# First modulation chunks reordered by halves of the features around the first projection chunk

**Profiler page.** One profiled execution on the slowest core, in us unless ns is written; L12 is line 12 of the kernel. 1 busy time (PEld: TensorE's weight loads), 2 busy tenths in 40 slices (PEclk: granted clock), 3 DMA queues, 4 the chain that ended last, 5 costly groups with the idle time before them and its releaser, 6 DMA issues.

```text
span 2166.6 us, 27371 instructions
## 1 busy us (share of the span) xinstructions
PE 1996.9 (92%) x11623; PEld 1279.9 (59%) x11623; DVE 447.2 (21%) x1088; ACT 385.0 (18%) x819; POOL 126.8 (6%) x104
## 2 busy tenths in 40 slices
PE   4999996799999999987998999889989899999995
PEld 2554546787555578754586553548635356858582
DVE  2440116411000000137424110111002011111131
ACT  2221211302000000244312110211103121212120
POOL 0000123200000000000001000110010101010201
PEclk7999997899999999998797999999999999999998
DMA  9564411022654552211044556997569988989894
GB/s 333 188 243 155 155 44 54 1 78 78 200 189 155 163 166 80 96 63 48 1 135 163 197 193 208 323 379 249 211 215 379 355 298 286 355 288 352 293 366 161
DMA packets 232510, 427.53 MB, mean 197 GB/s; under 512 B 16030, under 2 KB 87165, under 8 KB 232062
## 3 DMA queue, kind: packets, MB, share of 16 engines
q1 hardware_dynamic: 219086, 412.50, 54.7%
q0 software_dynamic: 10208, 12.09, 1.6%
q10 hardware_dynamic: 3088, 1.06, 0.2%
HBM read 427.52 MB, written 25.85 MB: 209 GB/s over the span
## 4 chain that ended last, share of the span: by engine, by line
PE 69%; DVE 4%; DMA 3%; issue 2%; another core or an unknown queue 1%; ACT 1%; SPq 0%; POOL 0%; POOLq 0%; DVEq 0%; ACTq 0%
PE bank L910 22%; PE bank L1008 13%; PE bank L684 11%; PE bank L505 7%; PE bank L702 5%; PE bank L935 2%; DMA ring<-in_moe_w_gate_dram 2%; PE bank L443 1%; PE bank L475 1%; PE bank L774 1%; PE bank L773 1%; PE bank L749 1%; PE bank L738 1%; DMA ring<-in_moe_w_down_dram 1%
## 5 line engine op out<-in xcount | busy, mean ns | idle before, releaser
L910 PE MATMUL bank<-ring,HTXN 128*32 128x384 f32 (+3 forms) x4352 | 423.5, 399 | 34.6 <-issue 18.4
L910 PEld LDWEIGHTS bank<-ring,HTXN 128*32 128x32 f32 (+2 forms) x4352 | 294.2, 123 | 156.3 <-issue 125.4
L1089 ACT ACTIVATE arena<-bank 128x512 f32<-128x512 f32 (+2 forms) x328 | 152.0, 528 | 556.0 <-PE bank L1008 199.7
L1008 PE MATMUL bank<-ring,arena 128*96 128x512 f32 (+2 forms) x640 | 229.8, 599 | 5.4 <-DMA ring<-in_moe_w_down_dram 5.4
L684 PE MATMUL bank<-HTXN,ring 128*128 128x384 f32 x704 | 231.7, 490 | 2.7 <-DVE HTXN L1436 2.7
L505 PE MATMUL bank<-ring,HTXN 128*128 128x512 f32 (+4 forms) x624 | 197.0, 477 | 3.7 <-DVE HTXN L1436 2.7
L684 PEld LDWEIGHTS bank<-HTXN,ring 128*128 128x128 f32 x704 | 133.6, 191 | 94.8 <-issue 5.5
L1882 DVE TENSOR_TENSOR arena<-arena,bank 128x512 f32<-128x512 f32 x120 | 76.7, 683 | 511.1 <-PE bank L910 475.3
L505 PEld LDWEIGHTS bank<-ring,HTXN 128*128 128x128 f32 x624 | 114.8, 191 | 81.8 <-issue 71.8
L1008 PEld LDWEIGHTS bank<-ring,arena 128*96 128x96 f32 (+2 forms) x640 | 79.9, 157 | 138.4 <-issue 124.6
L1364 ACT ACTIVATE arena<-bank 128x512 f32<-128x512 f32 x120 | 65.0, 599 | 395.6 <-PE bank L910 385.1
(11 more groups left out here) (280 smaller groups left out, 1469.2 us busy)
## 6 DMA issues: line engine op xcount, KB each, us to landing
ring<-in_moe_w_gate_dram SPq DMA_DIRECT2D x64, 1024.0 KB, 6.7
ring<-in_moe_w_up_dram SPq DMA_DIRECT2D x64, 1024.0 KB, 6.4
ring<-in_moe_w_down_dram SPq DMA_DIRECT2D x64, 1024.0 KB, 7.4
ring<-in_w_mod_dram SPq DMA_DIRECT2D x24, 2048.0 KB, 12.4
arena<-in_moe_w_gate_dram SPq DMA_DIRECT2D x24, 1024.0 KB
arena<-in_moe_w_up_dram SPq DMA_DIRECT2D x24, 1024.0 KB
arena<-in_moe_w_down_dram SPq DMA_DIRECT2D x24, 1024.0 KB
ring<-in_w_in_dram SPq DMA_DIRECT2D x10, 2048.0 KB, 9.0
```

The lines of the kernel that those rows point to most:

```text
L910: last = mm(bank[row:row + rows_, col:col + cn], xe[:, i, k, at:at + rows_], wt[:, c0:c0 + cn], start=(k == 0 and col == 0), stop=(k == KT ...
L1008: last = mm(out, act_of(f, i, w), wt[:, f % 2, 512 * h:512 * h + 512], start=(f == 0), stop=(f == FT - 1))
L1089: return act_fn(out, in_, ACT.Copy)
```

**Starting point.**

- median of 3 runs: 2171.1 us (2166.95 to 2175.86)
- the profiled execution, own time: 2168.39 us
- its span in the trace: 2166.6 us
- TensorE matmul busy: 1996.9 us, 92% of the span
- VectorE / ScalarE busy: 447.2 us (21%) / 385.0 us (18%)
- mean granted TensorE clock: 0.956 of full speed
- read from HBM: 427.52 MB, 209 GB/s over the span

**Reference program.**

```python
silu_ctx = jax.nn.silu(c_ctx)
silu_c = jax.nn.silu(c)
...
mp = jnp.split(silu_ctx @ w_mod[i] + b_mod[i], N_MOD, axis=-1)
ms = jnp.split((silu_c @ w_mod[i] + b_mod[i])[:, None, :], N_MOD, axis=-1)
hp = modulate(xp, mp[0], mp[1])      # rms_norm(x) * (1 + scale) + shift
hs = modulate(xs, ms[0], ms[1])
...
z, xbc, dt_raw, u, v = jnp.split(h @ w_in, [i1, i2, i3, i4], axis=-1)
xbc = jax.nn.silu(centred_dwconv(xbc, conv_w, conv_b))
```

**Patch.** The order of chunks becomes mod 0, mod 2, xbc 0, mod 1, mod 3, xbc 1, mod 4, xbc 2, mod 5, xbc 3, mod 6, mod 7; it was mod 0 to 3, xbc 0, mod 4, xbc 1, mod 5, xbc 2, mod 6, xbc 3, mod 7. `HT` is made in two halves of the features: half 0 needs mod 0 and 2 only, and both ScalarE (tiles 0 and 2) and VectorE (tile 1) produce it. The four output blocks of xbc 0 are begun with the first four of their eight matmuls; amid them stand the rows and columns of mod 1 and 3 and the transposes of half 1; then the four blocks are finished. The mod chunk behind xbc 0 is moved back by one place, so that two of them stand behind xbc 3. The tables and the eight small parameter loads are issued from ScalarE's queue in place of SyncE's, and ScalarE's nine other small loads are issued behind its last modulation. Two more ring loads are issued ahead of the load of `w_sp`.

```diff
@@ -264,6 +264,7 @@
...
         xn_ready, x_updated, mod_ready, sv_ready = sems("xn_ready", "x_updated", "mod_ready", "sv_ready")
+        mod_half, = sems("mod_half")
         raw_zero, conv_done, cv_ready, vn_ready = sems("raw_zero", "conv_done", "cv_ready", "vn_ready")
@@ -281,6 +282,7 @@
         MOD_WITH = {"v": 8, "u": 10}
+        MOD_ORDER = [[0, 2, 1] + list(range(3, 12)), list(range(12))]
         def kmaj(w):
@@ -308,10 +310,11 @@
...
         for j in range(4):
-            mod_chunk(0, j)
-        for j in range(4):
+            for first in ((0, 2) if j == 0 else ()):
+                mod_chunk(0, first)
             chunk(("xbc", j), (0, win[:, :, D + 512 * j:D + 512 * j + 512]))
-            mod_chunk(0, 4 + j)
+            for behind in ((1, 3), (4,), (5,), (6, 7))[j]:
+                mod_chunk(0, behind)
         V0 = D + 2048 + 32 + D
@@ -415,10 +418,10 @@
...
-            def fill(label):
-
-                b = turn[0] % BANKS
-                turn[0] += 1
+            def fill(label, bank=None):
+
+                b = turn[0] % BANKS if bank is None else bank
+                turn[0] += bank is None
                 fills[b] += 1
@@ -463,25 +466,26 @@
...
-            def mod_rows(layer, j):
+            def mod_rows(layer, j, at=None):
...
                 w = part(label, KT, 512)
-                bank, full = fill(("mr", layer, j))
+                bank, full = fill(("mr", layer, j), at)
                 for k in range(KT):
...
-            def mod_columns(layer, j):
+            def mod_columns(layer, j, at=None):
                 pe.wait_ge(*drained(("mr", layer, j)))
-                bank, full = fill(("mc", layer, j))
+                bank, full = fill(("mc", layer, j), at)
+                side = MOD_ORDER[layer].index(j) % 2
                 for m in range(4):
-                    last = mm(bank[:, 2 * m:2 * m + 2], mrow[:, j % 2, m * P:(m + 1) * P], pick, start=True, stop=True)
+                    last = mm(bank[:, 2 * m:2 * m + 2], mrow[:, side, m * P:(m + 1) * P], pick, start=True, stop=True)
                 last.then_inc(full, 1)
@@ -507,32 +511,61 @@
...
             pe.wait_ge(sv_ready, 1)
+            def first_rows(half):
+                for t in range(NT):
+                    pe.wait_ge(xn_ready, t + 1)
+                    blocks(("nt", 0, t, half), [XN[:, t, (4 * half + k) * P:(4 * half + k + 1) * P] for k in range(4)])
+
             mod_rows(0, 0)
-            for j in range(4):
-                if j + 1 < 4:
-                    mod_rows(0, j + 1)
-                mod_columns(0, j)
-            to_feature_major(0)
-            ht_ready(0)
+            mod_columns(0, 0)
+            mod_rows(0, 2)
+            first_rows(0)
+            mod_columns(0, 2)
+            for t in range(NT):
+                pe.wait_ge(*drained(("nt", 0, t, 0)))
+            landed(("xbc", 0))
+            w = part(("xbc", 0), KT, 512)
+            begun = [fill(("xbc", m, "p")) for m in range(4)]
+            spare = turn[0] % BANKS
+            turn[0] += 1
+
+            def begin(m):
+                for k in range(4):
+                    mm(begun[m][0][:, 0:TOK], w[:, k, m * P:(m + 1) * P], HT[:, k, :], start=(k == 0), stop=False)
+
+            begin(0)
+            begin(1)
+            mod_rows(0, 1, spare)
+            begin(2)
+            mod_columns(0, 1, spare)
+            mod_rows(0, 3, spare)
+            first_rows(1)
+            begin(3)
+            mod_columns(0, 3, spare)
...
                 w = part(label, KT, 512)
+                for t in range(NT if j == 0 else 0):
+                    pe.wait_ge(*drained(("nt", 0, t, 1)))
                 for m in range(4):
-                    bank, full = fill(("xbc", 4 * j + m, "p"))
-                    for k in range(KT):
+                    bank, full = begun[m] if j == 0 else fill(("xbc", 4 * j + m, "p"))
+                    for k in range(4 if j == 0 else 0, KT):
                         last = mm(bank[:, 0:TOK], w[:, k, m * P:(m + 1) * P], HT[:, k, :], start=(k == 0), stop=(k == KT - 1))
...
-                mod_rows(0, 4 + j)
                 if j > 0:
-                    mod_columns(0, 3 + j)
-                else:
+                    mod_rows(0, 3 + j)
+                if j > 1:
+                    mod_columns(0, 2 + j)
+                if j == 0:
                     pe.wait_ge(wsp_loaded, 16)
                     blocks("wsp", [praw[:, 2 + g, :] for g in range(SGRP)])
+            mod_rows(0, 7)
+            mod_columns(0, 6)
             pe.wait_ge(small_loaded, 16 * 9)
@@ -1111,9 +1144,10 @@
...
             def mod_row(layer, j):
-                if j >= 2:
-                    act.wait_ge(*filled(("mc", layer, j - 2)))
-                evacuate(("mr", layer, j), [(mrow[:, j % 2, :], bank_of(("mr", layer, j))[:, :])])
+                n = MOD_ORDER[layer].index(j)
+                if n >= 2:
+                    act.wait_ge(*filled(("mc", layer, MOD_ORDER[layer][n - 2])))
+                evacuate(("mr", layer, j), [(mrow[:, n % 2, :], bank_of(("mr", layer, j))[:, :])])
@@ -1121,14 +1155,14 @@
...
-            def modulated(n, layer, i):
-
-                for t in range(NT):
+            def modulated(n, layer, i, tiles=range(NT), half=0):
+
+                for t in tiles:
                     s = 0 if t == 0 else 1
-                    label = ("nt", n, t, 0)
+                    label = ("nt", n, t, half)
                     act.wait_ge(*filled(label))
-                    for k in range(4):
-                        last = act_fn(HT[:, k, t * P:(t + 1) * P], bank_of(label)[:, k * P:(k + 1) * P], ACT.Identity,
+                    for k in range(4 * half, 4 * half + 4):
+                        last = act_fn(HT[:, k, t * P:(t + 1) * P], bank_of(label)[:, (k % 4) * P:(k % 4 + 1) * P], ACT.Identity,
                                       bias=modT[:, layer, i * KT + k, s:s + 1], scale=modT[:, layer, (i + 1) * KT + k, s:s + 1])
@@ -1138,24 +1172,34 @@
...
+            act.dma_start(CST[:, :], const_dram).then_inc(const_loaded, 16)
+            act.dma_start(praw[0:8, 0, :], c_ctx.rearrange("(k p) -> k p", p=P)).then_inc(prow_loaded, 16)
+            act.dma_start(praw[8:16, 0, :], c[0].rearrange("(k p) -> k p", p=P)).then_inc(prow_loaded, 16)
+            act.dma_start(praw[16:112, 0, :], b_mod.rearrange("l (m p) -> (l m) p", p=P)).then_inc(prow_loaded, 16)
+            act.dma_start(praw[0:80, 1, :], conv_w[0].rearrange("i (c p) -> (i c) p", p=P)).then_inc(prow_loaded, 16)
+            act.dma_start(praw[80:96, 1, :], conv_b[0].rearrange("(c p) -> c p", p=P)).then_inc(prow_loaded, 16)
+            act.dma_start(praw[96:104, 1, :], ssd_norm[0].rearrange("(c p) -> c p", p=P)).then_inc(prow_loaded, 16)
+            act.dma_start(praw[104:108, 1, :], b_sp[0]).then_inc(prow_loaded, 16)
+            act.dma_start(praw[108:111, 1, :], q_a_norm[0].rearrange("(c p) -> c p", p=P)).then_inc(prow_loaded, 16)
             act.wait_ge(*drained("col"))
...
+            mod_row(0, 0)
+            act.wait_ge(x_loaded, 32)
+            norm_squares(0)
+            root(("n", 0), NT)
+            mod_row(0, 2)
+            act.wait_ge(mod_half, 1)
+            modulated(0, 0, 0, (0, 2))
+            mod_row(0, 1)
+            mod_row(0, 3)
+            act.wait_ge(mod_ready, 1)
+            modulated(0, 0, 0, (1,), 1)
             for out, src in ((dtb_r, dt_bias.rearrange("a d h -> a (d h)")), (alog_r, a_log.rearrange("a d h -> a (d h)")),
...
             act.dma_start(wrt[:, :, :], kmaj(router[0])).then_inc(small_loaded, 16)
-
-            for j in range(2):
-                mod_row(0, j)
-            act.wait_ge(x_loaded, 32)
-            norm_squares(0)
-            root(("n", 0), NT)
-            for j in range(2, 4):
-                mod_row(0, j)
-            act.wait_ge(mod_ready, 1)
-            modulated(0, 0, 0)
@@ -1169,12 +1213,13 @@
...
                                             (raw[:, ct % 4, 2 * PAD + P:2 * PAD + P + LAT], b[:, P:TOK])])
-                if ct % 4 == 3:
-                    mod_row(0, 4 + ct // 4)
+                if ct % 4 == 3 and ct > 3:
+                    mod_row(0, 3 + ct // 4)
                 if ct == 3:
...
                     conv_silu(ct - 2)
+            mod_row(0, 7)
             conv_silu(14)
@@ -1427,13 +1472,13 @@
...
-            def modulated(n, layer, i):
-                for t in range(NT):
+            def modulated(n, layer, i, tiles=range(NT), half=1):
+                for t in tiles:
                     s = 0 if t == 0 else 1
-                    label = ("nt", n, t, 1)
+                    label = ("nt", n, t, half)
                     dve.wait_ge(*filled(label))
-                    for k in range(4, 8):
-                        last = v.tensor_scalar(HT[:, k, t * P:(t + 1) * P], bank_of(label)[:, (k - 4) * P:(k - 3) * P],
+                    for k in range(4 * half, 4 * half + 4):
```

(42 more changed lines are left out.)

**Effect.** About level: a run takes 0.27% less time than it did.

The changed kernel takes 2162.07 us in the median of 22 runs (2154.47 to 2169.1), and the kernel before, run beside it 22 times, 2169.1 us. The ratio is 0.9973, with a 95% interval of 0.9961 to 0.9985: by that ratio, which the text goes by from here on, faster by 5.9 us, between 3.3 and 8.5. The profiled execution has a span of 2156.0 us.

A forecast was written before the change was run, and what follows sets the result against it. TensorE was taken as load-bound for the first 53 us, then busy, so only xbc 0's end counts: 70 plus 2 for the clock, 72 against 74.15, a gain of about 2 to 4. Forecast 2167.5 us, range 2160 to 2174.

The forecast's parts named there:

- mod 2 lands at about 23 us: Start of the kernel: moved tables and deferred ScalarE loads bring the second modulation chunk to about 23 us, from 27.16.
- a shorter way to them from mod 2: TensorE between mod 2 and first halves: rows 3.60, columns 1.35, half the transposes 2.7, estimated 5 for copies, bias, modulation.
- The sum behind that start: TensorE's path from the first halves of xbc 0, begun at about 36 us, to its end at 72, clock included.
- first halves, clock included: First halves of xbc 0: 10.4 us, half of 20.88, plus about 2 if begun at clock 0.50.
- rows and columns of mod 1 and 3: TensorE's work amid xbc 0, between its first and second halves: about 6 us.
- transposes of half 1: TensorE's transposes amid xbc 0, ahead of its second halves: 2.7 of 5.36 us.
- wait for bias and modulation: A tail ahead of the second halves of xbc 0, for bias and modulation of half 1: about 4 us.
- second halves: Last part of xbc 0 on TensorE: 10.4 us, ending at about 70 before the clock is counted.
- one fall of the clock: TensorE in xbc 0: a first half begun at clock 0.50, as behind a short idle before, adds about 2 us.
- 17 us of earlier start gives back most: xbc 0: most of the 17 us of earlier start is lost, since mod work and the second tail now lie inside.
- Nothing later takes it back: After xbc 0: the net gain of about 2 to 4 us is kept to the end of the kernel.
- The way to the other side: xbc 0: mod 1 and 3 late, clock mostly 0.50 in first halves, over 12 us added, time 2179; slower 0.06.

**Why the prediction was right on the time, and which of its terms was mis-sized.**

**The main cause.** The change is 5.9 us faster because its early loads land sooner, not because of the new order of the chunks or the halves. With the loads moved alone (tables and parameters on ScalarE's queue, ScalarE's nine small loads put behind its last modulation) and the kernel otherwise as before, the time was 2158.47 us, 0.9963 of the kernel before, and the `dt` matmuls, which stand behind the same work in every one of these kernels, began 12.0 us earlier (135.12 in place of 147.08). With the order and the halves alone it was 2169.17, 1.0014 of the kernel before (interval 1.0001 to 1.0028), and they began 1.4 us earlier. Of the 12.0, deferring the nine small loads gives 8.3 alone, and moving the tables and parameters, by which the first chunk is issued at 0.75 us in place of 4.32, gives 3.75 alone. Those nine loads are 1.04 MB in 2590 packets; while they ran, the rate fell to 185 GB/s, and the weight stream lost 2.19 MB in 27 us. The Trainium skill, "DMA: Bandwidth & Descriptors", section "Specifications", gives 512 B as the least size for full rate; the trace before agrees in direction, as from 24 to 28 us 672 packets of the small loads with 0.09 MB took 15.1% of the DMA engines' time, and 671 of the weight stream with 1.34 MB took 96.2%. Packet size is not the whole cause: in the deepest hole, from 12 to 13 us, the small loads moved only 50 packets, 3.6% of the engines' time, and the engines stood partly idle, for a reason that stays open.

**Forecast: 2167.5 us, a gain of 2 to 4.** It came to 2162.07 and 5.9 (3.3 to 8.5), on the forecast side and within the range of 2160 to 2174. The range also held the time before, 2169.1, so the hit by itself says little of the mechanism.

**Step that failed: mod 2 lands at about 23 us.** Mod 2 is the second modulation chunk of the new order. The forecast took the moved loads to be worth 4 us on the 27.16 us at which the second chunk landed before. Mod 2 was there at 19.64, so the term is 7.5. In the forecast's own sum this term was already more than the whole gain: with the second chunk still at 27.16 the sum puts the end of xbc 0 about 4 us behind 72, at 76, which is later than the 74.15 before. So the order and the halves gained nothing by it, and the forecast did not say so. The trace before had held the sign of a larger term: the third and fourth chunk of 2.1 MB landed 6.2 and 5.8 us behind the one ahead (27.16, 33.33, 39.08), which is 340 to 365 GB/s, while packets of ScalarE's small loads were in flight for most of the time; from 39 to 46 us, with none of them left, it was 386. The first halves are the first four of the eight matmuls of each block of xbc 0. Together with a shorter way to them from mod 2 (10.65 us in place of 13) they began at 30.29 in place of 36; this 5.7, less the 1.1 of the next point, is the miss on the end of xbc 0 (67.36 in place of 72).

**The sum behind that start.** From the first halves to the end of xbc 0 the forecast had 36 us (36 to 72), and the trace has 37.1 (30.29 to 67.36), but errors cancel in it, by luck: two terms came out 4.3 us larger together, the other three 2.2 us smaller.

| | forecast | measured |
|---|---|---|
| first halves, clock included | 12.4 | 8.16 + 2.85 + 2.75 = 13.8 |
| rows and columns of mod 1 and 3 | 6 | 1.90 + 0.95 + 1.90 + 0.95 = 5.7 |
| transposes of half 1 | 2.7 | 1.53 |
| wait for bias and modulation | 4 | 3.31 |
| second halves | 10.4 | 13.29 |

The rows overlap a little, so they add up to more than the 37.1. The forecast priced one fall of the clock; there were two. The second halves stand behind a wait of 3.31 us too, and the clock granted from 55 to 60 us was 0.52.

**"17 us of earlier start gives back most" was right.** With order and halves alone the first halves began 16.5 us ahead of xbc 0 before, and the end of xbc 0 came 1.5 us earlier. Of the 15.0 us given back, about 7.2 are the rows, columns and transposes that now lie inside, 3.7 are waits, mainly for the modulation of half 1, and 5.0 are the slower records of xbc 0 (25.8 in place of 20.88 us); the three overlap a little. Only the last part is the clock. For the first halves a run of the whole change shows it: with 13 matmuls of the identity, whose results nobody reads, in the wait ahead of the first halves, the clock from 30 to 35 us was 1.00 in place of 0.50, and 16 records took 5.40 in place of 8.16 us. The time was 2159.25 us, 0.9957 of the kernel before, which is not clear of noise from the 0.9973 without them. That the default is the slow clock, and activity of TensorE lifts it, is what the Trainium skill says in "TensorE: Matmul & The Clock Gate", section "Part 1: The HAM clock gate"; the trace agrees, with a granted clock of 0.50 and 0.52, so 1.2 GHz, behind the two waits, and 1.00, so 2.4 GHz, where the first wait was filled.

**Order and halves cost at the mark, once the loads are fast.** With the loads moved alone the `dt` matmuls began at 135.12, and with order and halves added at 140.32, 5.2 us later. The 64 records of xbc 0 took 22.26 us in one piece, and 8.16 + 2.85 + 2.75 + 13.29 = 27.1 in halves: 4.8 us more, so most of the 5.2. In time the two are not told apart: 0.9963 (0.995 to 0.9976) of the kernel before with the loads alone, 0.9973 (0.9961 to 0.9985) with the whole change. The reason to split xbc 0 was the wait for the third and fourth modulation chunk, and the faster loads had already shortened it: the fourth was there at 30.70 us, so xbc 0 in one piece began at 40.00.

**"Nothing later takes it back" was wrong by about 1 us.** Of the 6.76 us at the `dt` matmuls 5.70 are left at the output projection; with the loads alone 12.0 became 9.3. The loss lies in the scan, between 311 and 426 us. With the loads alone it is TensorE's own records there: 88.3 us busy in place of 85.7, so 2.6 of the 2.7; GpSimd's work was the same, 39.2 us. Why they are slower was not tried and stays open, and so does why order and halves alone are 1.0014 of the kernel before, with the trace 0.4 us ahead at the output projection.

**The way to the other side did not happen.** Mod 1 and 3 were there in time: TensorE began their rows at 38.38 and 44.19 us without a wait for a load.

**What to carry to other kernels.**

At the start of a kernel that waits for its first weights, look at what else is in the queues: here nine small loads that are needed much later cost the stream about twice their bytes, and putting them behind the critical loads gave more than a new order of the work. When one diff moves loads and work together, price each alone from the trace, and ask of the second what the first has left to gain. Splitting a dense block of matmuls to fill a wait makes new short waits, and here the matmuls behind each began at half clock.

**What the runs showed of the hardware that was not expected.**

- 1.04 MB of small loads on a second queue took 2.19 MB from the stream of weights on the first; the rate fell to 185 GB/s in holes, and was 388 without them.
- At the start of the `dt` matmuls, in one trace each, the two moves of loads add up almost exactly: 3.75 us with the tables and parameters moved alone, 8.3 with the small loads deferred alone, 12.0 with both. The medians of the times are too coarse to show it.
- A small packet costs an engine more per byte: from 24 to 28 us, 0.09 MB in 672 packets took 15.1% of the DMA engines' time, and 1.34 MB in 671 packets 96.2%. Yet in the deepest hole of the rate the engines were partly idle, with few small packets on the way.
- 3.15 us of matmuls on the identity, whose results nobody reads, made the kernel's real matmuls 2.76 us faster (8.16 to 5.40), by the granted clock of 1.00 in place of 0.50.
